# The v bias of a gMLP front as a K=18 matmul, with Gelu read from PSUM

### Which function is being tuned?

```python
z = gelu(h @ w_in + b_in)            # h: (tokens, 1024), w_in: (1024, 6144)
u, v = z[..., :3072], z[..., 3072:]
v = layernorm(v, ln_g, ln_b)         # over all 3072 columns
v = einsum('gij,bnjgc->bnigc', w_s * mask, v) + b_s   # mixes 128 positions, 8 groups
y = u * v
return y @ w_out + b_out
```

### What was edited?

The bias comes in as 18 rows of 512 (three copies of its six chunks); GpSimd makes of them three bf16 pieces of each value, and a 0/1 matrix that picks the three rows of a chunk. TensorE adds them with a K=18 matmul at the end of each v chunk, and ScalarE takes the Gelu straight from PSUM, so VectorE's adds go. The first chunk is loaded and converted in quarters; the load of `b_s` and the mixing loads are issued later, the row sums come after the first u chunk instead of after v chunk 4, and the products within a mixing step are reordered.

```diff
                 if c == 0:
-                    sp.dma_start(raw[0][:, 0:CH // 2], stream[0, :, 0:CH // 2]).then_inc(sem("first_half_loaded"), 16)
-                    sp.dma_start(raw[0][:, CH // 2:CH], stream[0, :, CH // 2:CH]).then_inc(raw_loaded[0], 16)
+                    for q in range(QUARTERS):
+                        at = slice(CH // QUARTERS * q, CH // QUARTERS * (q + 1))
+                        loaded = sem(f"quarter_loaded{q}") if q < QUARTERS - 1 else raw_loaded[0]
+                        sp.dma_start(raw[0][:, at], stream[0, :, at]).then_inc(loaded, 16)
...
-                if c < 2:
-                    at = slice(0, 512) if c == 0 else slice(512, HALF)
-                    sp.dma_start(vbias[:, at], v_bias[at].partition_broadcast(P)).then_inc(sem(f"vbias_loaded{c}"), 16)
+                if c == 1:
+                    sp.dma_start(spread_row[:, :], b_s).then_inc(sem("bs_loaded"), 16)
...
+            def bias_pieces():                      # GpSimd
...
+                pool.wait_ge(sem("vbias_loaded"), 16 * 3)
+                for m in range(2):
+                    nc.gpsimd.tensor_copy(bias_part, bias_rest)                            # to bf16
+                    nc.gpsimd.tensor_scalar(bias_part, bias_part, row_at[0:3 * NV, m:m + 1], None, ALU.mult)
+                    nc.gpsimd.tensor_tensor(bias_rest, bias_part, bias_rest, ALU.subtract)
+                nc.gpsimd.tensor_copy(bias_rows, bias_rest)
...
+            for r in range(3):
+                pool.dma_start(bias_rest[NV * r:NV * (r + 1), :], v_bias.rearrange("(c n) -> c n", c=NV))
...
-            pool.wait_ge(raw_loaded[2], 16)
+            bias_pieces()
+            pool.wait_ge(raw_loaded[1], 32)
             pool.dma_start(wm, mix_main).then_inc(sem("mix_loaded"), 16)
             pool.dma_start(wp, mix_prev).then_inc(sem("mix_loaded"), 16)
...
                 for c in range(NV):                 # ScalarE
                     split_hi(c + WSP)
-                    act.wait_ge(sem("v_biased"), 3 * c + 1)
-                    nc.scalar.activation(vm[...], vm[...], ACT.Gelu_apprx_tanh)
-                    act.wait_ge(sem("v_biased"), 3 * c + 3)
-                    nc.scalar.activation(ve[:, c, :], ve[:, c, :], ACT.Gelu_apprx_tanh)
+                    act.wait_ge(sem("v_mm"), c + 1)
+                    nc.scalar.activation(vm[...], mids[c % 2], ACT.Gelu_apprx_tanh)
+                    act.wait_ge(split_used, c + 1)
+                    nc.scalar.activation(ve[:, c, :], pb[4 + c % 2][:, 0:256], ACT.Gelu_apprx_tanh)
...
                 for c in range(NV):                 # VectorE
-                    if c >= 2: split_lo(c + 2)
-                    dve.wait_ge(sem("v_mm"), c + 1)
-                    nc.vector.tensor_tensor(vm[...], mids[c % 2], vbias[...], ALU.add)
-                    dve.wait_ge(split_used, c + 1)
-                    for z in range(2):
-                        nc.vector.tensor_tensor(ve[at, c, :], pb[4 + c % 2][at, 0:256], vbias[at, ...], ALU.add)
-                    if c < 2: split_lo(c + 2)
+                    split_lo(c + 2)
                     if c:
                         v_stats(c - 1)
...
             def v_chunk(c):                         # TensorE
                 if c >= 2:
-                    pe.wait_ge(sem("v_biased"), 3 * (c - 1))
+                    pe.wait_ge(sem("v_gelu"), 2 * (c - 1))
...
+                mm = nc.tensor.matmul(bank, bias_pick[:, c, :], bias_rows, start=False, stop=True)
                 mm.then_inc(sem("v_mm"), 1)
...
+                for z in range(2):
+                    mm = nc.tensor.matmul(bank_e[OWN * z:OWN * z + OWN, 0:256], bias_pick[:, c, 0:OWN],
+                                          bias_rows[:, 256 * z:256 * z + 256], start=False, stop=True)
                 mm.then_inc(split_used, 1)
...
             def mix(c):
-                for f in range(4):
-                    nc.tensor.matmul(mix_bank(c, f), vm[...], wm[:, g, :], start=True, stop=False)
-                    mm = nc.tensor.matmul(mix_bank(c, f), ve[rows_, ...], wp[rows_, g, :], start=False, stop=True)
+                for pair in ((0, 2), (1, 3)):
+                    for f in pair:
+                        nc.tensor.matmul(mix_bank(c, f), vm[...], wm[...], start=True, stop=False)
+                    for f in pair:                  # rows_: 0 to 63 for f < 2, 64 to 127 for the others
+                        mm = nc.tensor.matmul(mix_bank(c, f), ve[rows_, ...], wp[rows_, g, :], start=False, stop=True)
```

More of the change, by code:

```diff
@@ L41 @@
 NSPLIT = NV + NU + NOUT
-ROWSUM_AFTER = 4
+QUARTERS = 4
 D_Q0, D_KV, D_Q, D_WO, D_Q1 = 0, 4, 5, 7, 9
@@ L86, in build @@
         ones = sb("ones", [P, P])
+        row_at = sb("row_at", [P, 2])
+        chunk_at = sb("chunk_at", [P, NV])
         iota16 = sb("iota16", [P, TOPK])
@@ L116, in build @@
         u_T = a.take(HALF).rearrange("p (f t) -> p f t", f=FT)
-        vbias = a.take(HALF)
-        mix_add = vbias.rearrange("p (f t) -> p f t", f=FT)
+        mix_add_flat = a.take(HALF)
+        mix_add = mix_add_flat.rearrange("p (f t) -> p f t", f=FT)
         wm = a.take(1024).rearrange("p (g i) -> p g i", g=GROUPS)
@@ L124, in build @@
         heT = [a.take(256, BF16).rearrange("p (k t) -> p k t", k=KT) for _ in range(2)]
+        y_at = a.at
         yf = [a.take(512) for _ in range(2)]
@@ L133, in build @@
         heTf = vm[:, D:D + 512].rearrange("p (k t) -> p k t", k=KT)
+        bias_rest = mix_add_flat[0:3 * NV, 0:512]
+        bias_part = vm[0:3 * NV, HALF // 2:HALF // 2 + 256].bitcast(BF16)
+        bias_rows = arena[0:3 * NV, y_at:y_at + 256].bitcast(BF16)
+        bias_pick = arena[0:3 * NV, y_at + 256:y_at + 256 + NV * P // 2].bitcast(BF16).rearrange("p (c t) -> p c t", c=NV)
         a = Area()
@@ L226, in parts, with hi_seen @@
             return [w[:, 0:CH // 2].bitcast(BF16), w[:, CH // 2:CH].bitcast(BF16)]
+        def hi_seen(c, h):
+            return 2 * (h + 1) if c == 0 else QUARTERS + 2 * (c - 1) + h + 1
         def mix_bank(c, f):
@@ L254, in _ @@
             sp.dma_start(xe, x_prev).then_inc(sem("xe_loaded"), 16)
-            sp.dma_start(spread_row[:, :], b_s).then_inc(sem("bs_loaded"), 16)
             for c in range(NSPLIT):
@@ L304, in _ @@
         def _(pool):
+            def bias_pieces():
+                nc.gpsimd.memset(row_at[:, :], 1.0).then_inc(sem("row_at"), 1)
+                for n in range(2):
+                    pool.wait_ge(sem("row_at"), n + 1)
+                    nc.gpsimd.affine_select(out=row_at[:, n:n + 1], in_=row_at[:, n:n + 1], pattern=[[0, 1]],
+                                            compare_op=ALU.is_ge, fill=0.0, base=-NV * (n + 1),
+                                            channel_multiplier=1).then_inc(sem("row_at"), 1)
+                pool.wait_ge(sem("row_at"), 3)
+                pool.wait_ge(sem("vbias_loaded"), 16 * 3)
+                for m in range(2):
+                    nc.gpsimd.tensor_copy(bias_part, bias_rest).then_inc(sem("bias_split"), 1)
+                    pool.wait_ge(sem("bias_split"), 3 * m + 1)
+                    nc.gpsimd.tensor_scalar(bias_part, bias_part, row_at[0:3 * NV, m:m + 1], None, ALU.mult) \
+                        .then_inc(sem("bias_split"), 1)
+                    pool.wait_ge(sem("bias_split"), 3 * m + 2)
+                    nc.gpsimd.tensor_tensor(bias_rest, bias_part, bias_rest, ALU.subtract).then_inc(sem("bias_split"), 1)
+                    pool.wait_ge(sem("bias_split"), 3 * m + 3)
+                nc.gpsimd.tensor_copy(bias_rows, bias_rest).then_inc(sem("bias_split"), 1)
+                pick = chunk_at[0:3 * NV, :]
+                nc.gpsimd.tensor_tensor(pick, ident[0:3 * NV, 0:NV], ident[0:3 * NV, NV:2 * NV], ALU.add) \
+                    .then_inc(sem("chunk_at"), 1)
+                pool.wait_ge(sem("chunk_at"), 1)
+                nc.gpsimd.tensor_tensor(pick, pick, ident[0:3 * NV, 2 * NV:3 * NV], ALU.add).then_inc(sem("chunk_at"), 1)
+                pool.wait_ge(sem("chunk_at"), 2)
+                nc.gpsimd.tensor_copy(bias_pick, pick.unsqueeze(2).broadcast_to([3 * NV, NV, P])) \
+                    .then_inc(sem("chunk_at"), 1)
+                pool.wait_ge(sem("chunk_at"), 3)
+                pool.wait_ge(sem("bias_split"), 7)
             pool.dma_start(cols[:, :], columns).then_inc(sem("cols_loaded"), 16)
+            for r in range(3):
+                pool.dma_start(bias_rest[NV * r:NV * (r + 1), :], v_bias.rearrange("(c n) -> c n", c=NV)) \
+                    .then_inc(sem("vbias_loaded"), 16)
             nc.gpsimd.memset(ident[:, :], 0.0).then_inc(sem("pool_chain"), 1)
@@ L334, in _ @@
             pool.wait_ge(sem("bs_ready"), 2)
-            pool.wait_ge(sem("v_biased"), 3 * NV)
             sums = [rowsum[:, g, :].unsqueeze(1).broadcast_to([P, FT_GROUP, P]) for g in range(GROUPS)]
@@ L340, in _ @@
                 nc.gpsimd.tensor_tensor(mix_add[:, ft, :], sums[g], gain, ALU.mult).then_inc(sem("mix_add_scaled"), 1)
```

(90 more changed lines are left out.)

### Where does the old version spend its time?

How to read it: one execution, slowest core, us unless ns; L and a number is a source line. 1 busy time by engine, 2 the same in 40 slices (tenths; PEclk the granted TensorE clock), 3 DMA queues, 4 the chain that set the end, 5 groups by cost and what they waited for, 6 DMA issues and landing times.

```text
span 893.3 us, 7888 instructions; the slowest of 8 cores (868.4 to 893.3 us)
## 1 busy us (share of the span) xinstructions
PE 629.2 (70%) x2714; PEld 284.9 (32%) x2714; DVE 505.2 (57%) x1120; ACT 219.7 (25%) x446; POOL 408.9 (46%) x430
## 2 busy tenths in 40 slices
PE   6889899957687776867676666768983556455565
PEld 2447775542242322424232222224540002001001
DVE  4589998476447373563827456342544736437443
ACT  4367845120212111120201212012321201202101
POOL 1111910056456555464565555542017555555651
PEclk9999999977898999999999999899896558555557
DMA  8999978999999999999999999998959999999995
GB/s 237 323 334 333 332 269 271 277 266 314 318 322 321 325 320 325 308 315 326 321 326 314 323 319 320 323 319 256 341 175 301 333 310 319 294 314 315 324 326 184
DMA packets 62079, 272.32 MB, mean 305 GB/s; under 512 B 7172, under 2 KB 7428, under 8 KB 57688
## 3 DMA queue, kind: packets, MB, share of 16 engines
q0 software_dynamic: 55856, 202.99, 70.7%
q1 hardware_dynamic: 6184, 68.83, 24.2%
HBM read 271.27 MB, written 0.26 MB: 304 GB/s over the span
## 4 chain that ended last, share of the span: by engine, by line
DMA 56%; PE 19%; DVE 15%; issue 4%; POOL 4%; ACT 1%; SPq 0%; POOLq 0%; DVEq 0%; ACTq 0%
DMA arena<-in_v_table,arena 37%; DMA arena<-in_u_table,arena 14%; PE acc L1135 7%; DMA raw<-in_stream 6%; DVE wsp L602 4%; PE acc L1026 4%; POOL arena L369 2%; DVE arena L813 2%; POOL arena L377 1%; PE bank L1080 1%; PE bank L1224 1%; PE bank L1156 1%; PE bank L996 1%; DVE junk L779 1%; DVE junk L782 1%
## 5 line engine op out<-in xcount | busy, mean ns | idle before, releaser
L1135 PE MATMUL acc<-arena 128*128 128x512 f32 (+1 forms) x768 | 384.4, 770 | 228.1 <-DMA arena<-in_v_table,arena 205.5
L813 DVE SCALAR_TENSOR_TENSOR arena<-arena,mid 128x1024 f32<-128x1024 f32 x192 | 231.0, 1219 | 237.5 <-DMA arena<-in_u_table,arena 237.5
L377 POOL DMA_INDIRECT arena<-in_v_table,arena x192 | 181.4, 945 | 205.6 <-PE acc L1135 178.9
L1135 PEld LDWEIGHTS acc<-arena 128*128 128x128 f32 (+1 forms) x768 | 116.6, 201 | 489.1 <-issue 412.3
L369 POOL DMA_INDIRECT arena<-in_u_table,arena x192 | 182.1, 948 | 179.6 <-DVE arena L784 115.6
L530 ACT ACTIVATE arena<-arena 128x4 f32<-128x4 f32 x48 | 9.9, 206 | 408.8 <-DVE arena L813 408.8
L602 DVE TENSOR_TENSOR wsp<-raw,wsp 128x2048 bf16<-128x2048 f32 x36 | 86.0, 2419 | 21.4 <-ACT wsp L413 21.4
L413 ACT CAST wsp<-raw 128x2048 bf16<-128x2048 f32 x36 | 66.7, 1897 | 50.1 <-DMA raw<-in_stream 36.8
L971 PE MATMUL mid<-wsp,arena 128*128 128x512 bf16 x144 | 39.0, 433 | 8.0 <-ACT wsp L413 5.2
L540 ACT ACTIVATE arena<-ident,arena 128x128 f32<-128x128 f32 x128 | 40.8, 389 | 7.9 <-DVE arena L823 7.9
L823 DVE SCALAR_TENSOR_TENSOR arena<-arena,routing 128x4 f32<-128x4 f32 x48 | 10.7, 224 | 54.1 <-ACT arena L530 54.1
(11 more groups left out here) (216 smaller groups left out, 506.9 us busy)
## 6 DMA issues: line engine op xcount, KB each, us to landing
raw<-in_stream SPq DMA_DIRECT2D x25, 2048.0 KB, 17.9
wsp<-in_stream SPq DMA_DIRECT2D x4, 2048.0 KB, 16.2
arena<-in_u_table,arena POOLq DMA_INDIRECT x192, 17.1
arena<-in_v_table,arena POOLq DMA_INDIRECT x192, 16.5
raw<-in_stream SPq DMA_DIRECT2D x2, 1024.0 KB, 10.8
wsp<-in_stream SPq DMA_DIRECT2D x2, 1024.0 KB, 10.3
arena<-in_v_bias SPq DMA_DIRECT2D x1, 1280.0 KB, 24.2
xres<-in_x_main SPq DMA_DIRECT2D x1, 512.0 KB, 4.5
```

Source lines behind the costliest of these rows:

```text
L377: pool.indirect_dma_start(v_rows[g % V_RING], None, v_tables[layer], bass.IndirectOffsetOnAxis(ap=expert[:, r, k:k + 1], axis=0)) \
L813: nc.vector.scalar_tensor_tensor(u_rows[g % U_RING], u_rows[g % U_RING], 1.0, mid[:, :], ALU.mult, ALU.mult, accum_out=dots[:, r, k:k + 1] ...
L1135: mm = nc.tensor.matmul(dst, weights, v_rows[g % V_RING][:, 512 * half:512 * half + 512], start=g == 0, stop=g == last)
```

### How fast was the old version?

| | |
|---|---|
| time, median of three runs (lowest to highest) | 888.51 us (888.1 to 893.29) |
| profiled execution: its own time / its span | 893.29 us / 893.3 us |
| span of the cores | 868.4 to 893.3 us |
| busy, slowest core: PE / DVE / ACT / POOL | 629.2 / 505.2 / 219.7 / 408.9 us |
| DMA: bytes, mean rate over the span | 272.32 MB, 305 GB/s |
| chain that ended last: DMA / PE / DVE / issue / POOL / ACT | 56 / 19 / 15 / 4 / 4 / 1 % |
| load of `raw<-in_stream`, 2048 KB: issue to landing, median | 17.9 us |
| load of `arena<-in_v_bias`, 1280 KB: issue to landing | 24.2 us |

### Faster or slower?

Run time went down by 1.1%.

| | before | changed |
|---|---|---|
| time, median of four runs | 890.9 us | 881.95 us |
| ratio, 95% interval | | 0.9893 (0.9845 to 0.9941) |
| profiled execution: its own time / its span | 893.29 / 893.3 us | 881.69 / 879.9 us |
| PE / DVE / ACT / POOL busy, core 5 | 629.2 / 505.2 / 219.7 / 408.9 us | 615.1 / 493.8 / 219.3 / 421.2 us |
| DMA bytes | 272.32 MB | 270.78 MB |

A forecast was written before the change was run, and what follows sets the result against it. The weight stream was taken to bound the front up to 112 us, then TensorE to 171.6 us. Gains of 4.4 + 5.0 = 9.4 us, cut to 7.5 for VectorE, gave 881 us from 888.51, range 873 to 889.

The forecast's parts named there:

- sum of two terms: Gain forecast for the kernel: 4.4 us at the front plus 5.0 us in the mixing, 9.4 us, cut to 7.5.
- The mixing order: Mixing steps: 64-row products of a pair side by side save two products of 0.42 us per step, six steps, 5.0 us.
- The front: Stretch before the mixing: TensorE reaches the first mixing product near 107.4 us instead of 111.77, 4.4 us gained.
- The mixing loads only move: Weight stream ahead of the mixing: these loads change place in the queue; no gain was counted for them.
- the broadcast: Weight stream: without the bias broadcast's 1.57 MB write the stream gains about 4.8 us.
- Chunk 2 near 43.5 us, and no gap from there: TensorE before the mixing: chunk 2 waits for ScalarE, starting near 43.5 us instead of 39.1, then runs nearly without a gap.
- VectorE was to take 1.9 of 9.4 us back: VectorE, busy 46.74 of 59.80 us, may take some gain back, so 9.4 us was cut to 7.5.
- The K=18 products: Small bias products on TensorE in the v chunks: estimated cost 0.4 us per chunk, 2.6 us in all.
- The way to slower: Four v chunks each wait 4.7 us for ScalarE to free banks, 19 us against 9.4: 898 us; slower by over 1%, 0.07.

### Why was the prediction right in sum, and where its steps missed?

**The main cause** of the gain is the new order of the products within the mixing steps. Alone on the kernel before it gives a ratio of 0.9873 (0.9808 to 0.9938), the whole change 0.9893; the whole change without it gives 0.9988 (0.9948 to 1.0028). The forecast of 881 us (873 to 889) met the 881.95 us, but with a sum of two terms of which one was too small and the other is not seen in the time. That the two errors make up for each other is luck.

- *The mixing order was to give 5.0 us, six steps of 0.84, because two 64-row products on different halves run side by side.* This was half of the mechanism, and mis-sized: a step fell from 3.23 to 2.03 us, by 1.20 and not 0.84. With all 64-row products forced onto one half it still fell to 2.46. So running side by side gave 0.43 us, half of its forecast, and 0.77 came from standing next to a product of the same row shape, which the forecast did not have. The kernel before changed between 128 and 64 rows eight times in a step, now it does so four times: some 0.19 us for each change that went, an estimate from these 0.77 us. The forecast had taken the 0.42 us from one product to the next as what running side by side saves of each pair, but about half of it goes with the change of shape: between two 128-row products, a pair of 64-row products takes 0.64 us on one half and 0.42 us on two, 0.22 us less. The timeline of TensorE's weight loads (PEld) and products, core 2 of the kernel before, and then core 2 with the new order alone, shows how:

```profile
130.38 0.38 PE L1008 MATMUL mid<-arena 128*128 128x128 f32 x2
130.69 0.29 PEld L1009 LDWEIGHTS mid<-arena 64*128 64x128 f32 x2
130.69 0.49 PE L1009 MATMUL mid<-arena 64*128 64x128 f32 x2
```
```profile
124.29 0.38 PE L1007 MATMUL mid<-arena 128*128 128x128 f32 x2
124.40 0.30 PEld L1007 LDWEIGHTS bank<-arena 128*128 128x128 f32 x2
124.51 0.39 PE L1007 MATMUL bank<-arena 128*128 128x128 f32 x2
```

  Behind a product of the other shape the weight load comes at 130.69, 0.31 us after the product's start, when that one is about done; behind one of its own shape it comes 0.11 us after the start, under the running product, and the next product starts after 0.22 us. The Trainium skill, "TensorEngine Tiling (Array Packing)", under "Key Properties", says that a change of the tiling mode drains TensorE and that different tiles work in parallel. By that rule both parts were to be had, and the trace agrees, at 0.77 and 0.43 us a step.
- *The front was to bring the first mixing product from 111.77 to 107.4 us, 4.4 us.* This is the step that failed. Core 5, from which it was read, did better (104.62), but on the middle core the first mixing product stood at 108.1 us before and 108.6 after, or at 105.3 with the same new front and the old mixing order, and in that kernel the new front gives no time that can be seen. What the stream gained was turned into waits. Chunk 3 was there 9 us earlier on core 5 (35.20 instead of 44.16 us) and 6 us on the middle core. But v chunk 2 had started at 36.2 us on the middle core and now starts at 41 to 47: on cores 4 and 5 of the changed kernel it needs a bank that is free only behind the conversion of chunk 3, a Gelu table load and two Gelus, and the other six come later still, held by GpSimd's operations on the bias and the lower clock after that wait. From there TensorE runs almost without a gap, and the way to the first mixing product is 63.7 us instead of 71.9 on the middle core. The 5 to 8 us lost at the start and the 8 us won behind it leave 0 to 3 us.
- *"The mixing loads only move", and the broadcast is worth 4.8 us of stream.* The first part held, the second was too small at chunk 3. On core 5 the mixing loads are issued at 49.00 us instead of 37.33, but that is not what brings chunk 3 earlier: with the broadcast put back unused, and the mixing loads still late, it came at 39.1 to 43.7 us on the four cores that can be read, as in the kernel before (38.0 to 44.2). So the broadcast costs 4 to 9 us there.
- *Chunk 2 near 43.5 us, and no gap from there.* The bank freed behind the second Gelu was foreseen; cores 4 and 5 started at 41.1 us for that reason. GpSimd's bias pieces were not: 10 operations on 18 partitions, ready between 24.8 and 29.5 us, for which TensorE waited up to 4.1 us. Behind a wait of 4.14 us its granted clock was 0.73 on average from 24 to 36.6 us. With the 0/1 matrix built before the bias rows land, no core waits for them, and the time is the same (882.03 us).
- *VectorE was to take 1.9 of 9.4 us back.* This held in size on most cores. From the first mixing product to the end of the gMLP TensorE waited 0.4 to 2.5 us for VectorE on the eight cores of the changed kernel, 1.7 us on the middle one, and in the kernel before it did not wait there. Core 5 has the shortest of these waits, 0.42 us (TensorE busy 54.71 of 55.13 us). At a clock of 1.00, that stretch took 58.16 us with the old order (core 7 of the changed kernel with it) and 52.54 us with the new one (core 2 of the kernel before with the new order alone): 6.8 us less TensorE time, of which 1.2 went to waits for VectorE.
- *The K=18 products, 0.4 us a chunk and 2.6 us in all.* Six times 0.4 is 2.4. They take 0.32 and 0.23 us from start to start, 0.55 together and 3.3 in all.
- *The way to slower, four v chunks each waiting 4.7 us for their bank,* did not come: only chunk 2 waited, 2.16 us on core 5, since TensorE and no longer the stream set the pace behind it.

What stays open: no run varied the PSUM bank of neighbouring products alone, though in the kernel before the next product started 0.42 us later into the same bank and into another. Open too is whether the 2.8 us that the new front gains at the mixing (105.3 against 108.1 us) reach the end. The interval of 0.9948 to 1.0028 allows it and allows nothing. Gelu ahead of the conversion of chunk 3, which would free the bank sooner, was not tried.

### What carries over to other kernels?

Where fp32 products of different row shapes alternate on TensorE, group them by shape and put the halves next to each other: that took a mixing step from 3.23 to 2.03 us and alone gave the kernel a ratio of 0.987, as much as the whole change. A stream that arrives 9 us earlier gives only what the next engine can take: look for the buffer that is freed last, here the bank behind ScalarE's queue, before counting the bytes. And read a front on every core and in more than one run: the slowest core showed 7 us of gain there where the middle one showed none, and 2.8 us in another run.

### What did the runs show of the hardware?

A small GpSimd operation took over three times as long beside VectorE's subtraction of two SBUF tensors. The same copy on 18 partitions, core 5 and core 2 of the changed kernel:

```profile
24.21 0.81 POOL L343 CAST arena<-chunk_at 18x768 bf16<-18x768 f32 x1
24.40 4.97 DVE L655 TENSOR_TENSOR wsp<-raw,wsp 128x2048 bf16<-128x2048 f32 x2 [0.58 <-ACT wsp L454]
```
```profile
24.03 5.12 DVE L655 TENSOR_TENSOR wsp<-raw,wsp 128x2048 bf16<-128x2048 f32 x2 [0.20 <-ACT wsp L454]
24.23 2.78 POOL L343 CAST arena<-chunk_at 18x768 bf16<-18x768 f32 x1
```

Begun 0.2 us ahead of the subtraction it took 0.81 us; begun 0.2 us behind it, 2.78 us. The Trainium skill, "GPSIMD Engine Reference", "Specifications", says that GpSimd shares its SBUF interfaces with VectorE and contends with instructions that have two SBUF inputs; the trace agrees, with 2 us more behind the subtraction's start. The six cores of this run on which the copy took 2.8 to 2.9 us are the six whose v chunk 2 starts at 44 to 47 us; on the other two it took 0.8 us, and they start at 41.1.
